# Softmax units of the first block's mixers in one run, with forgetting projections and five eighths of the output product between them

**Profile.** How to read it: one execution, slowest core, us unless ns; L and a number is a source line. 1 busy time by engine, 2 the same in 40 slices (tenths; PEclk the granted TensorE clock), 3 DMA queues, 4 the chain that set the end, 5 groups by cost and what they waited for, 6 DMA issues and landing times.

```text
span 2903.4 us, 37184 instructions
## 1 busy us (share of the span) xinstructions
PE 2830.2 (97%) x15022; PEld 2234.1 (77%) x15022; DVE 1458.2 (50%) x2032; ACT 985.7 (34%) x1485; POOL 227.5 (8%) x177
## 2 busy tenths in 40 slices
PE   9999998899999999999989999999999999999998
PEld 7888775488888788887746888877888666788887
DVE  5343565643434534445474434356755776544344
ACT  3222432632223422234254322245343212332223
POOL 0000021010000100001111000001100532100000
PEclk9999999999999999999999999999999999999999
DMA  4223231022232232223201322322200231222322
GB/s 153 91 90 108 84 103 51 1 97 92 90 105 84 91 107 91 91 94 106 92 1 48 129 99 90 101 95 58 80 24 26 65 96 58 86 91 90 103 85 87
DMA packets 54778, 241.87 MB, mean 83 GB/s; under 512 B 6328, under 2 KB 8696, under 8 KB 34320
## 3 DMA queue, kind: packets, MB, share of 16 engines
q1 hardware_dynamic: 52832, 233.38, 23.6%
q10 hardware_dynamic: 1440, 6.77, 0.6%
q0 software_dynamic: 400, 0.23, 0.0%
HBM read 238.34 MB, written 2.10 MB: 83 GB/s over the span
## 4 chain that ended last, share of the span: by engine, by line
PE 88%; DVE 7%; ACT 3%; issue 1%; DMA 1%; POOL 0%; POOLq 0%; DVEq 0%; ACTq 0%
PE psum L551 87%; DVE ring_lo L1919 2%; DVE stat L2123 1%; PE psum L901 1%; ACT highs L1444 1%; DVE scr L2131 0%; DMA ring<-in_wmix 0%; DVE highs L1919 0%; DVE hid L2112 0%; ACT highs L1511 0%; DVE scr L2108 0%; DVE scr L2110 0%; DVE hid_r L1919 0%; POOL scr L2684 0%; DVE hid L1979 0%
## 5 line engine op out<-in xcount | busy, mean ns | idle before, releaser
L551 PE MATMUL psum<-highs 128*128 128x512 f32 (+1 forms) x3776 | 1329.5, 390 | 18.3 <-DVE highs L1919 8.0
L551 PE MATMUL psum<-highs,ring_lo 128*128 128x512 f32 (+1 forms) x2696 | 1033.9, 391 | 0.0
L551 PEld LDWEIGHTS psum<-highs 128*128 128x128 f32 x3776 | 706.1, 188 | 177.2 <-issue 27.0
L551 PE MATMUL psum<-h_lo,highs 128*128 128x512 f32 x1952 | 760.3, 389 | 0.0
L1919 DVE TENSOR_TENSOR ring_lo<-ring,highs 128x2048 fp32r<-128x2048 f32 (+3 forms) x161 | 350.4, 2178 | 766.4 <-ACT highs L1511 693.5
L551 PEld LDWEIGHTS psum<-highs,ring_lo 128*128 128x128 f32 (+1 forms) x2696 | 506.4, 188 | 107.6 <-issue 0.2
L551 PEld LDWEIGHTS psum<-h_lo,highs 128*128 128x128 f32 x1952 | 366.1, 188 | 76.7 <-issue 0.5
L1511 ACT ACTIVATE highs<-ring 128x2048 fp32r<-128x2048 f32 x110 | 206.5, 1877 | 562.2 <-DMA ring<-in_wgu 540.6
L1919 DVE TENSOR_TENSOR highs<-hid,highs 128x512 fp32r<-128x512 f32 x220 | 157.5, 716 | 207.9 <-ACT highs L1538 115.6
L2684 POOL TENSOR_TENSOR scr<-scr 128x512 f32<-128x512 f32 x45 | 72.5, 1612 | 1687.6 <-ACT scr L1469 1686.3
L551 PE MATMUL psum<-highs,wdr_lo 128*128 128x512 f32 x488 | 190.1, 390 | 0.0
(11 more groups left out here) (402 smaller groups left out, 2814.1 us busy)
## 6 DMA issues: line engine op xcount, KB each, us to landing
ring<-in_wgu SPq DMA_DIRECT2D x105, 1024.0 KB, 5.0
wdr<-in_wd SPq DMA_DIRECT2D x110, 256.0 KB, 2.7
ring<-in_wd SPq DMA_DIRECT2D x25, 1024.0 KB, 4.9
ring<-in_wmix SPq DMA_DIRECT2D x22, 1024.0 KB, 4.9
ring<-in_wmix SPq DMA_DIRECT2D x24, 512.0 KB, 3.6
ring<-in_wproj SPq DMA_DIRECT2D x22, 512.0 KB, 3.6
ring<-in_wgu SPq DMA_DIRECT2D x10, 512.0 KB, 5.9
mixw<-in_wsmall ACTq DMA_DIRECT2D x3, 1280.0 KB, 7.0
```

The costliest lines, as they stand in the source:

```text
L551: return nc.tensor.matmul(o, w, r, start=start, stop=stop, skip_group_check=True)
```

**Starting point.**

| | before |
|---|---|
| time, median of 3 runs | 2909.14 us (2901.92 to 2909.7) |
| the profiled execution's own span | 2903.4 us |
| TensorE matmuls (PE) | 2830.2 us busy, 97% |
| TensorE weight loads (PEld) | 2234.1 us, 77% |
| VectorE (DVE) | 1458.2 us, 50% |
| ScalarE (ACT) | 985.7 us, 34% |
| share of PE in the chain that ended last | 88% |

**Computes.**

```python
for l in range(DEPTH):                       # DEPTH = 2
    x = x + 0.5 * swiglu(rmsnorm(x, ffn1_norm[l]), ffn1_w_gu[l], ffn1_w_down[l])
    x = x + hybrid_mixing(rmsnorm(x, mix_norm[l]), ...)
    x = x + 0.5 * swiglu(rmsnorm(x, ffn2_norm[l]), ffn2_w_gu[l], ffn2_w_down[l])

def hybrid_mixing(h, w_in, ...):
    z = h @ w_in
    ya = mla_mixer(z[..., o0:o1], z[..., o1:o2], z[..., o2:o3], ...)   # 6 heads, 64 + 32 rotated
    yb = pool_mixer(z[..., o3:o4], pool_w, pool_scale)                 # 256 channels
    yc = fox_mixer(z[..., o4:o5], z[..., o5:o6], fox_b_f)              # 6 heads, forgetting gates
    return jnp.concatenate([ya, yb, yc], axis=-1) @ w_out

def causal_block_attention(q, k, v, scale, log_decay_cum=None):   # for ya and yc, 128 queries at a time
    sc = jnp.einsum('bhqd,bhkd->bhqk', q_blk, k) * scale
    if log_decay_cum is not None:
        sc = sc + c_blk[..., :, None] - log_decay_cum[..., None, :]
    sc = jnp.where(kpos[None, :] <= qpos[:, None], sc, -jnp.inf)
    return jnp.einsum('bhqk,bhkd->bhqd', jax.nn.softmax(sc, axis=-1), v)
```

**Modification.** The order of TensorE's work in the mixer becomes: the first four items of the input projection; the MLA products; the fox queries of a second pair of heads; then 48 softmax units in which each unit carries two further steps of three matmuls. These 96 steps are the rest of the fox projections (8 for a pair's keys, 32 for the values, 16 for the last pair) and 40 of the output product (five of its eight input tiles: the three MLA pairs and the two pooling tiles). The last three input tiles' share is one more ring item, which runs after the softmax. Units go by pairs of heads, so that both heads' units of a query block follow each other; the product with the values is done per query block, in pieces of 128 columns, four units behind the scores. Weights for the MLA queries are packed so that 12 float32 matmuls make them, in place of 16. The first five eighths of the output are added to x within the softmax run, the last three eighths after it.

```diff
-MIX_COLS = [198, 256, 256, 256, 256, 256, 384]
+MIX_WORDS = [KD * MIX_FIRST] + [KD * 256] * 4 + [4 * 384] * 2 + [KD * 256] + [10 * P] * 4 + [24 * P]
+FOX_V, FOX_LAST, MIX_OUT, MIX_REST = 5, 7, 8, 12
...
+SPLIT_HIGH = {6: FOX_V + 1, 18: FOX_LAST, 23: MIX_OUT, 30: MIX_OUT + 1, 35: MIX_OUT + 2, 40: MIX_OUT + 3}
+SPLIT_LOW = {7: FOX_V + 1, 19: FOX_LAST, 24: MIX_OUT, 31: MIX_OUT + 1, 36: MIX_OUT + 2, 41: MIX_OUT + 3}
+REST_HIGH, REST_LOW = {46: 0, 47: 1}, {47: 0, 48: 1}
...
+def unit(u):
+
+    return u // 8, u % 8 // 2, u % 2
...
# TensorE: the MLA queries
-                for g in range(2):
+                for c0, bank in ((384, 1), (512, 2), (0, 3), (640, 4), (128, 5), (256, 6)):
                     for k in range(2):
-                        last = mm(psum[0:96, 5 + g, :], wq[:, k, 576 + 96 * g:672 + 96 * g], tmp[:, 3 + k, :], k == 0, k == 1)
-                    last.then_inc(p_sw, 1)
-                for a in range(HEADS):
...
+                        last = mm(psum[:, bank, :], wq[:, k, c0:c0 + P], tmp[:, 3 + k, :], k == 0, k == 1)
                     last.then_inc(p_mlaq, 1)
...
+                def fill(c):
+
+                    if c < 8:
+                        key_step(c)
+                    elif c < 40:
+                        value_step((c - 8) // 4, c % 4)
+                    elif c < 56:
+                        last_pair_step((c - 40) // 8, c % 8)
+                    else:
+                        out_step((c - 56) // 5, (c - 56) % 5)
 
                 def score(u):
-                    a, i = divmod(u, NT)
+                    p, i, e = unit(u)
+                    a = 2 * p + e
...
-                    if u >= 3:
-                        pe.wait_ge(expd, UNITS * l + u - 2)
...
+                    if u >= 2:
+                        pe.wait_ge(expd, UNITS * l + u - 1)
...
-                def attend(pair):
-                    pe.wait_ge(pt_put, UNITS * l + 8 * pair + 8)
-                    if pair >= 2:
-                        pe.wait_ge(y_split, 8 * l + pair - 1)
-                    for t in range(NT):
+                def attend(j):
+
+                    p, i = divmod(j, NT)
+                    pe.wait_ge(pt_put, UNITS * l + 2 * j + 2)
+                    if p and i == 0:
+                        pe.wait_ge(y_split, 6 * l + p)
+                    for t in range(i + 1):
                         for e in range(2):
-                            a = 2 * pair + e
+                            a = 2 * p + e
                             c = HD * (a % HEADS)
-                            last = mm(psum[HD * e:HD * e + HD, 5 + pair % 2, t * P:S],
-                                      vt[a // HEADS][:, t, c:c + HD], pt[a % 4][:, t, t * P:S], t == 0, t == NT - 1)
...
+                            last = mm(psum[HD * e:HD * e + HD, 5, i * P:(i + 1) * P], vt[a // HEADS][:, t, c:c + HD],
+                                      pt[(2 * j + e) % 4][:, t * P:(t + 1) * P], t == 0, t == i)
+                    last.then_inc(attended, 1)
...
+                for u in range(UNITS):
+                    score(u)
+                    fill(2 * u)
+                    if u >= 4 and u % 2 == 0:
+                        attend((u - 4) // 2)
+                    fill(2 * u + 1)
+                    if u in POOL_MM:
+                        pool_product(POOL_MM[u])
+                    if u >= 2:
+                        turn(u - 2)
...
+                for m in range(5):
+                    rest(m, (2,))
+                for m in range(5, KD):
+                    if m >= 6:
+                        pe.wait_ge(x_part, 8 * l + m + 1)
+                    rest(m, (0, 1, 2))
...
# VectorE
+                def add_part(m):
+
+                    if m % 2:
+                        dve.wait_ge(ring_free, used(n0 + MIX_OUT + m // 2))
+                    else:
+                        dve.wait_ge(wout_ready, 11 * l + m // 2 + 1)
+                    nc.vector.tensor_tensor(x[:, m, :], psum[:, 6 + m % 2, :], x[:, m, :], ALU.add).then_inc(x_part, 1)
```

More of the change, by code:

```diff
@@ L130 @@
 DOWN_COLS = [2 * HALF] + [4 * HALF] * 5
-OUT_SPLIT = {30: 0, 34: 1}
+SPLIT_HIGH = {6: FOX_V + 1, 18: FOX_LAST, 23: MIX_OUT, 30: MIX_OUT + 1, 35: MIX_OUT + 2, 40: MIX_OUT + 3}
+SPLIT_LOW = {7: FOX_V + 1, 19: FOX_LAST, 24: MIX_OUT, 31: MIX_OUT + 1, 36: MIX_OUT + 2, 41: MIX_OUT + 3}
+REST_HIGH, REST_LOW = {46: 0, 47: 1}, {47: 0, 48: 1}
+FOX_VALUES = {10: 0, 12: 1, 18: 2, 20: 3}
+FOX_Q, FOX_K = {0: 1, 24: 2}, {4: 1, 28: 2}
+POOL_MM, POOL_HIGH, POOL_LOW = {8: 0, 12: 1}, {9: 0, 13: 1}, {10: 0, 14: 1}
+Y_PUT = {8 * p + 10: p for p in range(HEADS - 1)}
+Y_SPLIT = {8 * p + 11: p for p in range(HEADS - 1)}
+PART_ADD = {31: 0, 33: 1, 36: 2, 38: 3, 41: 4, 43: 5, 46: 6, 48: 7}
+V_TILES = (0, 1, 0, 1, 2, 3, 2, 3)
 NEXT_ITEM = {1: 1, 5: 2, 9: 3, 13: 4, 17: 5}
@@ L143 @@
 LAST_FFN = LAYERS * LAYER_ITEMS + B2_ITEMS
-FIRSTS = [l * LAYER_ITEMS + o for l in range(LAYERS) for o in (0, FFN_ITEMS, FFN_ITEMS + MIX_ITEMS)] + [LAST_FFN]
-Y_HIGH = (12, 14, 16, 8, 9, 18, 20, 22)
-Y_LOW = (13, 15, 17, 10, 11, 19, 21, 23)
+FIRSTS = [l * LAYER_ITEMS + o for l in range(LAYERS)
+          for o in (0, FFN_ITEMS, FFN_ITEMS + MIX_REST, FFN_ITEMS + MIX_ITEMS)] + [LAST_FFN]
+Y_HIGH = (12, 14, 16, 18, 20, 22)
+Y_LOW = (13, 15, 17, 19, 21, 23)
 def down_item(k):
@@ L249, in build @@
         wd_hi = highs[:, 20:22, :]
-        foxv_hi = highs[:, 16:22, :].rearrange("p a b -> p (a b)")
-        out_hi = [hid_r[:, 4 * b:4 * b + 4, :].rearrange("p a b -> p (a b)") for b in range(2)]
+        rest_hi = hid_r[:, 0:6, :].rearrange("p a b -> p (a b)")
         z_lat = [hid[:, 2, :], hid[:, 0, :], hid[:, 1, :]]
@@ L541, in build @@
         for l in range(LAYERS):
-            for o, g, cols in ((0, G_N1, 2 * KD * P), (FFN_ITEMS, G_NM, KD * MIX_COLS[0]),
+            for o, g, cols in ((0, G_N1, 2 * KD * P), (FFN_ITEMS, G_NM, KD * MIX_FIRST),
                                (FFN_ITEMS + MIX_ITEMS, G_N2, 2 * KD * P)):
@@ L564, in first_gate_up @@
                 c = slice(half * KD * P // 2, (half + 1) * KD * P // 2)
+                if f % 2 and f < 2 * LAYERS:
+                    sp.wait_ge(first_high, 2 * FIRSTS.index(n0 - 1) + half + 1)
                 sp.dma_start(halves(ring[:, n0 % 2, :])[:, :, c], halves(wgu[f, 0])[:, :, c]).then_inc(first_in[half], 16)
@@ L614, in mixer @@
                     sp.dma_start(ring[:, s, 0:c], wmix[l, i][:, 0:c]).then_inc(ring_in[s], 16)
+                sp.wait_ge(ring_free, n0 + MIX_REST + 1)
+                for half in range(2):
+                    c = slice(half * 12 * P, (half + 1) * 12 * P)
+                    sp.dma_start(ring[:, (n0 + MIX_REST) % 2, c], wmix[l, MIX_REST][:, c]).then_inc(first_in[half], 16)
             for l in range(LAYERS):
@@ L785, in mixer, with views, item, project_step @@
             def mixer(l, n0, pi, n):
[L786 to L793, removed]
+                def views(i, cols, ks=KD):
+                    s = (n0 + i) % 2
+                    return [w[:, 0:ks * cols].rearrange("p (k c) -> p k c", k=ks) for w in (gu_hi[:, s, :], ring_lo[:, s, :])]
+                def item(i):
                     pe.wait_ge(ring_split, split_count(n0 + i))
-                    return views(i, cols)
-                def project(bank, w, c0, m, done):
+                def project_step(bank, w, c0, k):
+                    return mm3(psum[:, bank, :], (w[0][:, k, c0:c0 + P], w[1][:, k, c0:c0 + P]),
+                               (h_hi[:, k, :], h_lo[:, k, :]), k == 0, k == KD - 1)
+                def project(bank, w, c0, done):
                     for k in range(KD):
-                        last = mm3(psum[0:m, bank, :], (w[0][:, k, c0:c0 + m], w[1][:, k, c0:c0 + m]),
-                                   (h_hi[:, k, :], h_lo[:, k, :]), k == 0, k == KD - 1)
+                        last = project_step(bank, w, c0, k)
                     last.then_inc(done, 1)
-                w = views(0, 198)
+                w = views(0, MIX_FIRST)
                 pe.wait_ge(x_upd, 8 * n + 4)
@@ L842, in mixer @@
-                pe.wait_ge(lat_n, 3 * l + 3)
-                pe.wait_ge(cum_ready, l + 1)
-                w = item(6, 384)
-                for t in range(NT):
[L846 to L850, removed]
+                item(3)
@@ L880, in mixer @@
-                pe.wait_ge(mlaqn_put, 6 * l + 6)
[L881 to L885, removed]
+                    if p == 0:
+                        pe.wait_ge(foxq_put, 6 * l + 2)
+                    elif p == 1:
+                        pe.wait_ge(foxk_put, 6 * l + 2)
+                    else:
+                        pe.wait_ge(mlaqr_put, 6 * l + 1)
@@ new lines, in mixer @@
+                    mm(psum[:, (7, 0, 1)[p], :], wkv[:, p * P:(p + 1) * P], tmp[:, 5, :], True, True).then_inc(p_mlak, 1)
+                for t in (0, 1, 3, 2):
+                    if t == 2:
+                        pe.wait_ge(mlaqr_put, 6 * l + 5)
+                    elif t:
+                        pe.wait_ge(mlaqn_put, 6 * l + t + 1)
```

(138 more changed lines are left out.)

302 lines of the change are left out of this document (125 added, 177 removed).

**Predicted.** TensorE bounds the kernel; only its gaps can be won. Per mixer 31 us of gains, less 7 us for value pieces and 1 or 2 us late start, leave 23 us, 46 us for two: 2863 us, between 2835 and 2890.

**Effect.** Run time went down by 1.7%.

The changed kernel takes 2859.03 us (median of 4 runs, 2857.24 to 2862.45) against 2907.19 us for the kernel before, timed beside it (4 runs). The ratio is 0.9834, with a 95% interval of 0.982 to 0.9848: 48 us less. The profiled executions differ by 42.8 us (2903.4 and 2860.6 us).

The account below looks back on a forecast made before the run.

Parts of the forecast that it names:

- The cause: Both mixers: TensorE's dense work stays, only its gaps can be won; 20.8 us idle in the first mixer's windows.
- Ahead of the first score: Projections and MLA stage: 4.0 us and 4.1 us of TensorE idle time, slow clock, and 3.5 us for fewer products.
- four products fewer: MLA queries: four float32 products fewer, at about 0.9 us each, give 3.5 us a mixer.
- The MLA stage: Where the MLA heads are made: 4.1 us of idle TensorE, some slow clock, and 3.5 us for fewer float32 products.
- In and behind the run: Softmax run and after: 11.0 us and 1.7 us of gaps and slow clock won, against pieces and a late next stage.
- late start of the next stage: Behind the mixer: VectorE's eight residuals meet only 72 matmuls (16 us), so the next stage may start 1 or 2 us late.
- the cost of the pieces: Value products in 128-column pieces: 40 records a pair instead of 16; a third of 3.6 us for six pairs, 7 us lost.
- the steps were priced: Softmax run: 96 steps bring about 60 us of matmuls at 0.227 us each; the run becomes some 115 us long.
- The clock: Softmax run and two stages: without gaps the clock no longer falls (0.56, means 0.93 and 0.92), some 7 us a mixer.
- The rival: Weight splits between units stall in-order queues six or seven times a mixer, clock falling: 50 us lost, about 2945 us; slower 0.05.

**Why the prediction was right, and which of its terms were not.**

The forecast was 2863 us, 46 us less; 48 us were measured.

**The cause.** The forecast said that TensorE's dense work stays and only its gaps can be won, by moving steps of three matmuls between the softmax units. That holds: in the two mixers TensorE's idle time fell from 41.3 to 8.7 us, 32.6 of the 45.3 us that the mixers lost, and its busy time fell by 12.7 us. The moves are the main cause: with the moves alone, and the MLA heads' queries, keys and values made as before, the kernel took 2871.32 us, 36.7 us less than before. That kernel also has the new order of the units and the value products in pieces; the order was not run by itself. With only forty of the 96 steps put back behind the run, with their additions and two splits of weights, 21.3 us of the gain were lost again, and TensorE waited 5.3 us in the first mixer for ScalarE's copies of the transposed softmax blocks, where with the steps between the units it waited 0.3 us. The second cause is the stage that makes the MLA heads, with twelve float32 products in place of sixteen and rotations over several heads at once. It adds 12.3 us on top of the moves, and took off 18.5 us when put into the kernel before by itself. Half of the gain can even be had with no step moved: with this stage, and with the splits of weights in the run cut into pieces, the kernel took 2882.67 us, 24 to 26 us less than before; the changed kernel is another 24 us faster. The moves and the stage overlap: 36.7 and 18.5 us make more than 48, since moved work covers part of the old stage's waits: ahead of the first score TensorE was idle for 9.0 us in the kernel before, and for 2.8 us with the moves and the old stage.

**Ahead of the first score** the forecast had 13.3 us a mixer: 4.0 us of waits in the projections, 4.1 us of gaps and 1.7 us of slow clock in the MLA stage, and 3.5 us for four products fewer. The first mixer won 16.0 us there. The MLA stage was the term too small: it went from 26.95 us (469.64 to 496.59) to 15.16 us (426.05 to 441.21), 11.8 us and not 9.3. The four products fewer were sized right: the 30 float32 records of the changed kernel take 12.87 us, 0.429 us each, so eight fewer are 3.4 us. At that rate the 38 such records of the old stage, with 2.29 us for its eight narrower ones, are 18.6 us of work. So waits and slow clock cost it 8.3 us and not 4.1 and 1.7; the window from which the gaps were read ended ahead of the last wait, 0.89 us before the first score.

**In and behind the run** the forecast had 9.6 us a mixer: 11.0 and 1.7 us of gaps and 5.4 us of slow clock won, 7 us lost to value products in pieces of 128 columns, 1.5 us to a late start of the next stage. Six us were won. The first wrong step is the cost of the pieces. The forecast priced them at a third of 3.6 us a pair, for weight loads that might limit them; 40 records take 2.78 us (1.02, 0.80, 0.59 and 0.37), against 2.3 us for the 16 of before (532.55 to 534.86), so they cost 2.8 us a mixer, not 7. The Trainium skill, in "TensorE: Matmul & The Clock Gate", section "LDWEIGHTS (loading the stationary operand)", has the time of a weight load go by its columns: 64 columns are 53 ns, an estimate of 2.1 us for 40 loads by that page. The trace has more, 2.78 us for 40 records or 70 ns each, so that it doesn't show loads at that rate as the limit.

**What the forecast left out** is larger: a step costs more between float32 products than in a dense stretch. Its first matmul's follower starts 0.32 us after it (543.84 to 544.16), where 0.227 us is the rate of the output product. In one pair of 22.12 us the scores take 4.57 us, the transposes 2.17 us and the pieces 2.78 us, so 12.60 us are left for sixteen steps, 0.79 us each in place of 0.68. For 96 steps that is about 10 us a mixer, an estimate from this pair. Some 3 us of it only changed places: four transposes up to the score behind them took 0.49 us in the kernel before (529.71 to 530.20) and take 0.43 us now (559.63 to 560.06), and so with the rest of the transposes and scores. The run also came out longer than forecast: some 132 us from the first score to the transposes of its last units (446.97 to 578.70), where the forecast had some 115.

That the total came within 2 us of the forecast is therefore in part luck. In the first mixer, 2.7 us more than forecast were won ahead of the first score and 3.6 us less behind it: the pieces were priced 4 us too high and a late start of the next stage didn't come, the steps were priced 7 to 10 us too low, and the two sides nearly cancel.

**The clock** was forecast to give back 7 us a mixer. By the granted clock of the windows the first mixer lost 7.6 us before (0.02 of 107 us and 0.04 of 136 us) and loses 1.6 us now, 6 us back. In the kernel before, a fall to 0.56 over ten microseconds followed a 3.1 us wait of TensorE, for a normalisation that stood behind a split of weights. With the two splits of the run cut into four pieces each the kernel before took 2897.19 us in place of 2908.8, about a third of what the moves with the old stage give. The mean was also 0.66 and 0.83 in other stretches of ten microseconds with waits, and it is 0.99 to 1.00 where steps fill the run. Not every wait brought a fall: TensorE was idle for 2 us of ten at a clock of 1.00 (475 to 485 us, in the kernel before). The Trainium skill, same page, section "Part 1: The HAM clock gate", describes two levels of the clock, 1.2 and 2.4 GHz, with the lower one after idle time. The trace agrees in kind: scores of 512 columns took 0.87 us ahead of the 3.1 us wait (531.02 to 531.89) and 1.71 us after it (546.68 to 548.39), in a stretch with a granted clock of 0.50.

**The rival** was that the splits of weights between units stall the in-order queues six or seven times a mixer and the clock falls each time, 50 us in all. Three splits do come late in the first mixer, for 4.0 us together, and one stretch of ten microseconds, from 500 to 510 us, has a clock of 0.83. So it came in kind and at a tenth of the size.

**The late start of the next stage**, 1 or 2 us, didn't come: TensorE's waits in the first mixer are 4.3 us in all, the last of them at 580 us under the output product, and it waits for nothing from the mixer's end at 610 us to 640 us.

A reading that looked good from the two traces fell in the experiments: a pair of heads took 11.38 us bare before and 22.12 less 10.9 us now, so that the steps seemed to win nothing. But 11.38 us is a pair without stalls in the old order of units; in the new order, with the forty output steps behind the run, a bare pair takes 13.8 us, and with these steps nearly empty the kernel fell by 29 us and not by the 51 us that their matmuls take elsewhere.

**What to carry to other kernels.**

Where one engine is the limit on the whole and waits in a latency-bound stretch, dense work of the same engine that is ready by then can be moved between the units, in steps short enough that the other engines stay ahead; count its price there, and not its price in a dense stretch. Judge such a move by putting the work back behind the stretch and running it, since the time of a bare unit depends on the order and the buffers that the move brought with it. A stage that gets shorter can give part of it back in the clock of the stretch behind it: here 3.9 of 10.6 us in the first mixer.

**What the runs showed of the hardware that was not expected.**

With a shorter stage ahead of it, the first mixer's run was slower. With the MLA stage alone in the kernel before, three windows at the start of the run read:

```profile
475.00:485.00 10.00, 9.84 (x25) 4.37 (x23) 6.23 (x10) 6.58 (x13) 4.73 (x5) 1.00 0.00 1
485.00:495.00 10.00, 7.65 (x29) 5.00 (x30) 5.99 (x16) 5.79 (x17) 4.79 (x4) 0.66 0.00 0
495.00:505.00 10.00, 9.16 (x40) 4.52 (x41) 6.09 (x19) 6.32 (x21) 0.00 (x0) 0.82 0.00 1
```

TensorE had been all but fully busy, then waited in parts for 2.4 us of ten, and the clock's mean fell to 0.66 and 0.82. In the kernel before, whose longer stage still ran in part of these windows, TensorE was busy for 8.02, 7.88 and 7.96 us in the same three, with more and longer waits, and the clock was 1.00, 0.86 and 0.97. From the first score on, the first mixer with the short stage took 140.29 us at a mean clock of 0.93, where it had taken 136.38 us at 0.96; with the splits of weights in pieces besides, the clock there was 0.93 again. In the second mixer with the short stage alone the loss was only 0.9 us. These are single profiled executions. So what a gap costs in clock differs from one place to the next, and a forecast can give it a range only.
